# Two-layer hybrid trunk with experts on one core: last expert unit by output halves, last inner tiles turned in another order, final row sums and stores in halves

**Profiler page.** How to read it: one execution, slowest core, us unless ns; L and a number is a source line. 1 busy time by engine, 2 the same in 40 slices (tenths; PEclk the granted TensorE clock), 3 DMA queues, 4 the chain that set the end, 5 groups by cost and what they waited for, 6 DMA issues and landing times.

```text
span 1510.3 us, 22340 instructions
## 1 busy us (share of the span) xinstructions
PE 1479.1 (98%) x8690; PEld 1290.8 (85%) x8690; DVE 1109.8 (73%) x984; ACT 918.7 (61%) x860; POOL 71.3 (5%) x95
## 2 busy tenths in 40 slices
PE   6999999999999999999999999999999999999996
PEld 6889999899998889999788888888888888888885
DVE  5647466554446646566698888888888898898887
ACT  5655444434334655444577777777777777777774
POOL 4000000100001000000020000000000000000200
PEclk9999999999999999999999999999999999999998
DMA  8553443755526454441898998989999898998992
GB/s 328 189 174 140 164 159 130 314 210 194 173 77 251 169 169 166 141 168 56 351 379 341 395 398 348 420 341 397 382 362 419 345 395 368 375 418 344 380 421 91
DMA packets 60478, 417.02 MB, mean 276 GB/s; under 512 B 6961, under 2 KB 7089, under 8 KB 12161
## 3 DMA queue, kind: packets, MB, share of 16 engines
q1 hardware_dynamic: 54864, 397.43, 67.4%
q0 software_dynamic: 5552, 18.73, 3.2%
HBM read 405.09 MB, written 11.05 MB: 276 GB/s over the span
## 4 chain that ended last, share of the span: by engine, by line
PE 94%; DVE 3%; ACT 1%; issue 1%; DMA 1%; POOL 0%; POOLq 0%; DVEq 0%; ACTq 0%
PE ps L1564 30%; PE ps L1566 29%; PE ps L1565 29%; PE ps L1899 1%; PE ps L1670 1%; PE ps L1693 1%; DMA merged<-in_gain 1%; DVE w_lo L1032 0%; PE ps L1906 0%; PE ps L1679 0%; DMA raw<-in_moe_gu 0%; DVE w_lo L1329 0%; POOL rstd L508 0%; ACT w_hi L837 0%; PE ps L1915 0%
## 5 line engine op out<-in xcount | busy, mean ns | idle before, releaser
L1329 DVE TENSOR_TENSOR w_lo<-raw,w_hi 128x2048 fp32r<-128x2048 f32 x261 | 598.1, 2292 | 79.7 <-ACT w_hi L837 73.3
L837 ACT CAST w_hi<-raw 128x2048 fp32r<-128x2048 f32 x260 | 498.0, 1916 | 169.0 <-PE ps L1566 166.5
L1564 PE MATMUL ps<-act_hi,w_hi 128*128 128x256 f32 x1120 | 319.1, 285 | 1.8 <-DVE act_lo L1023 1.8
L1565 PE MATMUL ps<-act_lo,w_hi 128*128 128x256 f32 x1120 | 317.1, 283 | 0.0
L1566 PE MATMUL ps<-act_hi,w_lo 128*128 128x256 f32 x1120 | 317.0, 283 | 0.0
L1564 PE MATMUL ps<-w_hi,xs_hi 128*128 128x512 f32 x708 | 284.4, 402 | 0.6 <-DVE w_lo L1329 0.6
L1032 DVE TENSOR_TENSOR w_lo<-raw,w_hi 128x2048 fp32r<-128x2048 f32 x80 | 182.4, 2290 | 136.6 <-ACT w_hi L643 136.5
L1566 PE MATMUL ps<-w_hi,xs_lo 128*128 128x512 f32 x708 | 277.0, 391 | 0.0
L1565 PE MATMUL ps<-w_lo,xs_hi 128*128 128x512 f32 x708 | 276.2, 390 | 0.0
L643 ACT CAST w_hi<-raw 128x2048 fp32r<-128x2048 f32 x80 | 152.4, 1908 | 145.2 <-PE ps L1566 142.4
L1564 PEld LDWEIGHTS ps<-act_hi,w_hi 128*128 128x128 f32 x1120 | 214.8, 192 | 5.0 <-issue 3.7
(11 more groups left out here) (320 smaller groups left out, 1683.4 us busy)
## 6 DMA issues: line engine op xcount, KB each, us to landing
raw<-in_moe_gu SPq DMA_DIRECT2D x174, 1024.0 KB, 9.6
raw<-in_moe_w SPq DMA_DIRECT2D x88, 1024.0 KB, 9.5
raw<-in_mix_w SPq DMA_DIRECT2D x80, 1024.0 KB, 4.9
raw<-in_dense_gu SPq DMA_DIRECT2D x22, 1024.0 KB, 4.9
raw<-in_dense_w SPq DMA_DIRECT2D x11, 1024.0 KB, 4.9
x_rows<-zeros POOLq DMA_DIRECT2D x8, 512.0 KB, 6.3
xtok<-x_rows POOLq DMA_DIRECT2D x7, 512.0 KB, 8.2
y_rows<-yrow POOLq DMA_DIRECT2D x7, 512.0 KB, 9.0
```

The source lines that it names most:

```text
L837: act.copy(w_hi[:, slot, :], src).then_inc(e_hi[t], 1)
L1329: dve.tensor_tensor(w_lo[:, slot, :], raw[:, 3 * t + fs, :] if src is None else src, f32(w_hi[:, slot, :]), ALU.subtract).then_inc(e_lo[t], 1)
L1564: pe.matmul(o, a_hi, b_hi, start=start, stop=False, skip_group_check=True)
L1565: pe.matmul(o, a_hi, b_lo, start=False, stop=False, skip_group_check=True)
```

**Old kernel.**

| what | value |
|---|---|
| time, median of 3 runs | 1512.11 us (1512.0 to 1512.8) |
| time of the profiled execution | 1511.81 us |
| span of the profiled execution | 1510.3 us |
| PE busy | 1479.1 us, 98% |
| DVE busy | 1109.8 us, 73% |
| ACT busy | 918.7 us, 61% |
| chain that ended last | PE 94%, DVE 3%, ACT 1%, issue 1%, DMA 1% |

**Reference program.**

```python
def swiglu(h, w1, w3, w2):
    return (jax.nn.silu(h @ w1) * (h @ w3)) @ w2

def moe_swiglu(h, w_router, w1, w3, w2):
    logits = (h @ w_router).astype(jnp.float32)
    top_vals, top_idx = lax.top_k(logits, TOP_K)
    top_w = jax.nn.softmax(top_vals, axis=-1)
    gate = jnp.sum(jax.nn.one_hot(top_idx, N_EXPERTS, dtype=jnp.float32) * top_w[..., None], axis=-2)
    out = jnp.zeros_like(h)
    for e in range(N_EXPERTS):
        out = out + gate[..., e:e + 1] * swiglu(h, w1[e], w3[e], w2[e])
    return out

def reference(x, ...):
    for l in range(DEPTH):                       # DEPTH = 2
        x = x + hybrid_mixer(rms_norm(x, g_mix[l]), ...)
        h = rms_norm(x, g_ffn[l])
        x = x + (swiglu(h, ...) if l % 2 == 0 else moe_swiglu(h, ...))
    return rms_norm(x, g_final)
```

**Change tried.**

- TensorE's last steps: the tile of unit NF-2 is turned before the down-projection of unit NF-3, and goes to `late_h_hi`/`late_h_lo`; the tile of unit NF-1 is turned after it, into bank 2 instead of bank 3.
- The down-projection of unit NF-1 finishes one output half (6 matmuls, semaphore `l_down`) before it begins the other. ScalarE scales the first half when that half is done.
- VectorE makes `hid` and the split of NF-2 before the two halves of the last `w_lo`. Of the four row additions of `back`, two stand ahead of the split of the output (`y_lo`), and one behind each half of it.
- The last additions to `xres`, the row sums of squares, the scaling and the stores are done per half row (512 of 1024 columns). The sums are put together by one VectorE operation that also adds EPS.
- `hidden_hi`, `hidden_lo` and `normalise_half` get a parameter each for this. Some semaphores are merged: `wsm_loaded` into `small_loaded` (VectorE waits for all four small loads ahead of its first copy of `wsm`), `s_zero` and `r_zero` into `zeroed`, `s_fone` and `rows_zero` into GpSimd's own chain.

```diff
@@ -482,9 +482,11 @@
...
             for t in range(TT):
-                sp.wait_ge(f_scaled, t + 1)
-                sp.dma_start(out[0, t * P:(t + 1) * P, :], hn[:, t, :]).then_inc(out_stored, 16)
-            sp.wait_ge(out_stored, 16 * TT)
+                for half in range(2):
+                    cols = slice(half * UC, (half + 1) * UC)
+                    sp.wait_ge(f_scaled, 2 * t + half + 1)
+                    sp.dma_start(out[0, t * P:(t + 1) * P, cols], hn[:, t, cols]).then_inc(out_stored, 16)
+            sp.wait_ge(out_stored, 16 * 2 * TT)
         @block.gpsimd
@@ -623,7 +622,10 @@
...
             def second_half_square(n, t):
-                act.wait_ge(x_ready, TT * (n - 1) + t + 1)
+                if n < 2 * L:
+                    act.wait_ge(x_ready, TT * (n - 1) + t + 1)
+                else:
+                    act.wait_ge(e_add, t + 2)
                 act.activation(hn[:, t, UC:D], xres[:, t, UC:D], ACT.Square, scale=D ** -0.5,
@@ -931,13 +933,13 @@
...
                 silu_of(e, NF - 1, (NF - 1) % 3)
+                hidden_hi(e, NF - 2, late_h_hi)
                 late_w2(e, NF - 1, 1)
-                hidden_hi(e, NF - 2)
-                hidden_hi(e, NF - 1, late_h_hi)
-
-                act.wait_ge(e_used[2], NF * (e + 1) + 1)
+                hidden_hi(e, NF - 1, eh_hi[:, :, :], 2)
+
                 act.wait_ge(e_gsel, turn(e) + 1)
                 for half in range(2):
+                    act.wait_ge(l_down if half == 0 else e_used[2], k + 1 if half == 0 else NF * (e + 1) + 1)
                     act.activation(y_hi[:, half * UC:(half + 1) * UC], ps[:, 6 + half, :], ACT.Copy,
@@ -958,7 +960,10 @@
...
                 expert_pass(1)
-            square_sums(4)
+                act.wait_ge(e_add, TT * (NE + 1) + 1)
+            for t in range(TT):
+                first_half_square(4, t)
+                second_half_square(4, t)
         @block.vector
@@ -1463,21 +1467,20 @@
...
                                              ALU.subtract)
+                hidden(e, NF - 1, (NF - 1) % 3)
+                hidden_lo(e, NF - 2, late_h_hi, late_h_lo)
                 dve.wait_ge(e_hi[2], NF * (e + 1))
                 late_half(0)
-                hidden(e, NF - 1, (NF - 1) % 3)
-                hidden_lo(e, NF - 2)
                 late_half(1).then_inc(e_lo[2], 1)
-                hidden_lo(e, NF - 1, late_h_hi, late_h_lo)
+                hidden_lo(e, NF - 1, bank=2)
+                def rows_back(j, t):
+                    return dve.scalar_tensor_tensor(out=xres[:, t, :], in0=back[j * TT + t], scalar=(wt1, wt2)[j][:, t:t + 1],
+                                                    in1=xres[:, t, :], op0=ALU.mult, op1=ALU.add)
+
                 if k == 0:
                     dve.wait_ge(e_back, 16 * 2 * TT)
-                    for j in range(2):
-                        for t in range(TT):
-                            w = (wt1, wt2)[j]
-                            ins = dve.scalar_tensor_tensor(out=xres[:, t, :], in0=back[j * TT + t], scalar=w[:, t:t + 1],
-                                                           in1=xres[:, t, :], op0=ALU.mult, op1=ALU.add)
-                        link(ins)
-
+                    rows_back(0, 0)
+                    link(rows_back(0, 1))
                 for half in range(2):
@@ -1485,8 +1488,15 @@
...
                                              op1=ALU.subtract).then_inc(l_ylo if half == 0 else e_ylo, 1)
+                    if k == 0:
+                        link(rows_back(1, half))
                 for t in range(TT):
-                    scatter_add(e, t, late_bank(t))
+                    dve.wait_ge(e_add, TT * turn(e) + t + 1)
+                    for half in range(2):
+                        cols = slice(half * UC, (half + 1) * UC)
+                        dve.wait_ge(l_sc if half == 0 else e_sc, (TT * k if half == 0 else TT * turn(e)) + t + 1)
+                        dve.tensor_tensor(xres[:, t, cols], xres[:, t, cols], ps[:, late_bank(t) + half, :],
+                                          ALU.add).then_inc(xh_ready if half == 0 else e_add, 1)
             dve.sem_inc(e_h, 2)
@@ -1553,8 +1563,15 @@
...
             dve.wait_ge(e_add, TT + 1)
-            dve.sem_inc(x_ready, TT)
-            normalise_stream(4, f_scaled)
+            dve.wait_ge(xh_ready, TT * 2 * L)
+            for t in range(TT):
+                dve.wait_ge(n_sqh, TT * (2 * L - 1) + t + 1)
+                dve.wait_ge(n_sq, TT * 2 * L + t + 1)
+                dve.scalar_tensor_tensor(out=sumsq[:, t:t + 1], in0=rest[:, t:t + 1], scalar=EPS, in1=sumsq[:, t:t + 1],
+                                         op0=ALU.add, op1=ALU.add).then_inc(n_ms, 1)
+            for t in range(TT):
+                for half in range(2):
+                    normalise_half(4, t, half, f_scaled)
         @block.tensor
@@ -1882,21 +1899,23 @@
...
                     ins.then_inc(e_used[t], 1)
-            def edown(e, f, stop=False, slot=2, h=None, start=False):
+            def edown(e, f, stop=False, slot=2, h=None, start=False, last=False):
                 h_hi, h_lo = h or (eh_hi, eh_lo)
...
                 pe.wait_ge(e_lo[2], NF * e + f + 1)
-                for k in range(2):
-                    for half in range(2):
-                        cols = slice(k * D + half * UC, k * D + (half + 1) * UC)
-                        ins = mm3(ps[:, 6 + half, :], h_hi[:, k, :], h_lo[:, k, :], w_hi[:, slot, cols], w_lo[:, slot, cols],
-                                  start and k == 0, stop and k == 1)
+                for k, half in [(k, half) for half in range(2) for k in range(2)] if last else \
+                        [(k, half) for k in range(2) for half in range(2)]:
+                    cols = slice(k * D + half * UC, k * D + (half + 1) * UC)
+                    ins = mm3(ps[:, 6 + half, :], h_hi[:, k, :], h_lo[:, k, :], w_hi[:, slot, cols], w_lo[:, slot, cols],
+                              start and k == 0, stop and k == 1)
+                    if last and k == 1 and half == 0:
+                        ins.then_inc(l_down, 1)
                 ins.then_inc(e_used[2], 1)
-            def etranspose(e, f):
+            def etranspose(e, f, bank=3):
                 pe.wait_ge(e_h, NF * e + f + 3)
                 for k in range(2):
-                    ins = pe.transpose(ps[:, 3, k * CAP:(k + 1) * CAP], hid[:, k * P:(k + 1) * P], ident[:, :])
+                    ins = pe.transpose(ps[:, bank, k * CAP:(k + 1) * CAP], hid[:, k * P:(k + 1) * P], ident[:, :])
                 ins.then_inc(e_tr, 1)
@@ -1996,12 +2015,12 @@
...
                 e = NE * (k + 1) - 1
+                pe.wait_ge(e_hT, NF * e + NF - 2)
+                etranspose(e, NF - 2)
                 edown(e, NF - 3)
-                etranspose(e, NF - 2)
-                pe.wait_ge(e_hT, NF * e + NF - 1)
-                etranspose(e, NF - 1)
-                edown(e, NF - 2, False, 0)
-                edown(e, NF - 1, True, 1, (late_h_hi, late_h_lo))
+                etranspose(e, NF - 1, 2)
+                edown(e, NF - 2, False, 0, (late_h_hi, late_h_lo))
+                edown(e, NF - 1, True, 1, last=True)
                 for half in range(2):
@@ -2010,8 +2029,7 @@
...
                         ins = pe.matmul(o, pickT[:, t * P:(t + 1) * P], y_lo[:, cols], start=False, stop=True)
-                        if half == 1:
-                            ins.then_inc(e_sc, 1)
+                        ins.then_inc(l_sc if half == 0 else e_sc, 1)
             pe.sem_inc(e_used[2], 1)
```

More of the change, by code:

```diff
@@ L260, in hybrid_trunk @@
         small_loaded = sem("small_loaded")
-        wsm_loaded, wa2_loaded = sem("wsm_loaded"), sem("wa2_loaded")
+        wa2_loaded = sem("wa2_loaded")
         gain_loaded, out_stored = sem("gain_loaded"), sem("out_stored")
@@ L271, in hybrid_trunk @@
         evac_act, evac_dve = sem("evac_act"), sem("evac_dve")
-        s_zero, s_split, s_done, s_biased = sem("s_zero"), sem("s_split"), sem("s_done"), sem("s_biased")
-        s_aTc, s_ln, s_rows, s_fone = sem("s_aTc"), sem("s_ln"), sem("s_rows"), sem("s_fone")
+        zeroed, s_split, s_done, s_biased = sem("zeroed"), sem("s_split"), sem("s_done"), sem("s_biased")
+        s_aTc, s_ln, s_rows = sem("s_aTc"), sem("s_ln"), sem("s_rows")
         s_fout, s_frow, s_odd = sem("s_fout"), sem("s_frow"), sem("s_odd")
@@ L309, in hybrid_trunk @@
         e_pick, e_gath, e_xhi, e_x = sem("e_pick"), sem("e_gath"), sem("e_xhi"), sem("e_x")
-        rows_zero, zero_rows, r_place, e_sent = sem("rows_zero"), sem("zero_rows"), sem("r_place"), sem("e_sent")
+        zero_rows, r_place, e_sent = sem("zero_rows"), sem("r_place"), sem("e_sent")
         e_tok, e_y, y_stored, y_free, e_back = sem("e_tok"), sem("e_y"), sem("y_stored"), sem("y_free"), sem("e_back")
         e_pt, e_ptc, e_gsel, e_yhi, e_ylo = sem("e_pt"), sem("e_ptc"), sem("e_gsel"), sem("e_yhi"), sem("e_ylo")
-        e_sc, e_add = sem("e_sc"), sem("e_add")
```

(41 more changed lines are left out.)

**Outcome.** New time over old: 0.998, so close to no change.

| | before | after |
|---|---|---|
| time, median of 17 runs each | 1512.06 us (1511.3 to 1512.8) | 1508.76 us (1508.27 to 1509.63) |
| ratio after to before | | 0.998, 95% interval 0.9973 to 0.9986 |
| profiled execution: time, span | 1511.81 us, 1510.3 us | 1508.36 us, 1506.8 us |

The account below looks back on a forecast made before the run. The prediction took TensorE to bound the kernel until the last expert, with the change acting on the last 25 us. Savings of 1.4 + 1.3 + 0.1 + 0.5 = 3.3 us gave 1508.8 us, range 1508.1 to 1510.2.

Parts of the forecast that it names:

- 1.3 us at the squares: After the last addition to the residual: half-row squares trail the additions, only the last half stays behind; about 1.3 us saved.
- 0.5 us at the store: From the last scaling to the span's end, 3.1 us: with half a row left to move, 0.5 us saved.
- first step: Last expert's end: TensorE's 1.25 us gap closes, VectorE starts about as before and runs nearly without a gap; 1.4 us saved.
- step on the root: GpSimd's second inverse root, held 1.59 us while VectorE scales the first row: stays within 0.3 us, counted as 0.1 us.

**Why the prediction was right, and where a step of it failed.**

The forecast was 1508.8 us as the sum of four savings: 1.4 us ahead of the last addition to the residual, 1.3 us at the squares, 0.1 us at the root and 0.5 us at the store. The kernel took 1508.76 us against 1512.06 us. From the last up-projection to the end the two traces differ by 3.21 us, and for the four savings they give 1.22, 1.43, 0.24 and 0.32 us. Each term is off by 0.13 to 0.18 us, two up and two down, so that the sum hits closer than its terms: that part is luck, and the runs of the changed kernel alone spread over 1.4 us.

The main cause of the gain is the tail in halves: additions to the residual, squares, scaling and stores by half rows. Put alone into the kernel before, with the last expert's work ahead of it as it was, it took the time from 1511.88 to 1509.96 us, and the stage from the last up-projection to the end from 24.45 to 22.00 us. Four things lie in these 2.45 us. The half squares follow the additions, so that 0.87 us in place of 2.31 us pass between the last addition and the second sum of squares. The half additions start when half of the scatter is in, which ends them 0.5 us earlier (15.42 us behind the last up-projection in place of 15.94 us). Root and store give 0.24 and 0.25 us.

The prediction's first step was on the turns, TensorE's transposes of the last two inner tiles: with the 1.25 us gap of TensorE before the last of them closed, the first half output is ready before VectorE has done two row additions, and VectorE then runs nearly without a gap, for 1.4 us. It came near in size and failed in how the saving comes about. The gap did close, and TensorE had the first half done at 1492.85 us, ahead of the two additions at 1493.13 us. But VectorE's output split also needs the half that ScalarE scales, a step of 0.69 us for which the forecast allowed nothing there; it ended at 1493.64 us, and VectorE waited 0.59 us. VectorE began its row additions 0.39 us earlier, counted from the last up-projection, where the prediction had it start about as before; its waits up to the last addition fell from 1.50 to 0.59 us, and its work there took 0.08 us longer: together the 1.22 us. By the runs, 0.5 us of this are the half additions and 0.8 us the turns, less 0.1 us. The turns alone, with TensorE's pause filled by 12 unused matmuls, took 0.78 us off the stage: VectorE started its row additions 0.39 us earlier and no longer waited 0.40 us ahead of the output split.

The output halves of the last down-projection and the row additions parted around the split, to which the prediction gave the closing of VectorE's waits, save no time of VectorE. Without them, and with turns and tail as changed, a profiled run had a stage of 21.18 us against 21.24 us with them. What they do is keep TensorE's pauses before the two halves of the scatter at 0.32 and 0.78 us. Without them the pause is 2.29 us, and 7 of 11 runs took 1509.66 to 1510.30 us where the others took 1508.41 to 1508.59 us; no trace of one of the seven was taken. With the turns alone, too, 7 of 11 runs were slower by about 1.3 us, and the trace of one of them shows a granted clock of 0.54 in the scatter, so its lower level of 1.2 GHz for most of it, and matmuls of 0.63 us in place of 0.39 us. The prediction had no word of this: the same turns without the halves would have left the median 1 us higher. The Trainium skill, TensorE: Matmul & The Clock Gate, section What's actually happening, says that "the default state is throttled, and activity releases the throttle"; these runs agree, in that 12 unused matmuls in the pause kept the matmuls behind it at 0.40 us and did away with the slower group.

The parts do not add up. With output halves and parted additions but the turns as before, the kernel took 1510.23 us and its stage 22.75 us, 0.75 us more than with the tail alone: only two row additions are then left to do ahead of the first output split, which waits 1.64 us for TensorE and ScalarE, where VectorE waits 0.83 us in all with the tail alone. The turns bring 1.5 us with the halves in place and 0.8 us without.

The step on the root had the mechanism right: the second root is held while VectorE scales a row. The 1.59 us that the prediction gives for the hold are the root's whole time, of which about 1.0 us is the hold. The root took 1.54 us beside a scaling of 1024 columns, 1.03 us beside one of 512, and 0.54 us when the scaling was made to wait for it. The Trainium skill, SBUF — State Buffer, section Who interferes with whom, says that a VectorE instruction with two inputs in SBUF contends with a GpSimd instruction that reads SBUF; the scaling reads the row and the gains, and the three durations agree with it. The shorter hold takes away VectorE's wait of 0.44 us ahead of the second row, but four half scalings take 2.74 us where two whole ones took 2.57 us, so that 0.24 us were saved from the second sum to the end of the scaling, where 0.1 us was forecast. Making the scaling wait was no gain, since VectorE then stood still for 0.66 us and the stage grew by 0.53 us.

The store was mis-sized: half the bytes behind the last scaling saved 0.32 us of 3.10, not 0.5. From issue to landing a store of 512 KB takes 2.6 us in the median before, and one of 256 KB 2.4 us after.

**What to carry to other kernels.**

At the end of a kernel, where engines take turns on one small tile, try halving each step first: here it was most of the gain, without touching the matmuls ahead. When TensorE is made to finish earlier than the engine that feeds it next, look at the pause this opens: 1.62 us of it were harmless here, 2.29 us cost the gain in most runs. Judge a bundle of reorderings as a bundle: the output halves and parted row additions saved nothing of their own and cost 0.75 us without the turns, yet with them the 17 runs of the changed kernel show no second group.

**What the hardware showed that was not expected.**

- A pause of TensorE of 2.29 us, behind a stretch at the full clock, ended in a lower granted clock in one profiled run and not in another: 0.54 in the scatter with the turns alone, 1.00 in the same place with turns and tail. The run times of both kernels fall into two groups. The kernel before, with a pause of 1.62 us, shows matmuls of 0.50 and 0.40 us behind it and no second group in its runs.
- GpSimd's root ended while VectorE's four half scalings, which follow each other without a pause, were still going: it took 1.03 us from 1501.40 us, and VectorE went on scaling until 1504.02 us. The four took 2.74 us, as they did with no root beside them. That the root got in between the first and the second scaling fits this, and no row shows it outright.
